# Squares of two RMS norms kept in fp32 and added in pairs before the sum over partitions

## What was changed

The squares go in fp32 into a buffer for one pair, which is the upper half of the buffer of normed blocks (hyM, hyF); VectorE adds the pair into one bf16 block of the lower half (MA, FA), and TensorE sums four blocks in place of eight. The third and later squares wait for the add that frees the pair's buffer. PERIOD is ordered anew; in FIRST and LAST the adds are put between the steps that were there. The final norm (ZS, ZN) stays as it was.

```diff
+    sqM = hyM[:, 4:8, :].rearrange("p (h k) t -> p h (k t)", h=2).bitcast(F32)
+    sqF = hyF[:, 4:8, :].rearrange("p (h k) t -> p h (k t)", h=2).bitcast(F32)
...
         def MN(t, s):
             pst = take(MBANK[t, "MN", 0], s_mrs, 2 * t + 1)
-            for k in range(KC):
-                e.wait_ge(s_msq, 8 * t + k + 1)
-                i_ = mm(pst[:], onesD[:], hyM[:, k, :], k == 0, k == KC - 1)
+            for k in range(KC // 2):
+                e.wait_ge(s_msp, 4 * t + k + 1)
+                i_ = mm(pst[:], onesD[:], hyM[:, k, :], k == 0, k == KC // 2 - 1)
...
-                e.wait_ge(s_fsq, 8 * t + k + 1)
-                i_ = mm(pst[:], onesD[:], hyF[:, k, :], k == 0, k == KC - 1)
+            for k in range(KC // 2):
+                e.wait_ge(s_fsp, 4 * t + k + 1)
+                i_ = mm(pst[:], onesD[:], hyF[:, k, :], k == 0, k == KC // 2 - 1)
...
-            i_ = act(hyM[:, k, :], x_res[:, k, tile_slice(t)], AF.Square)
+            if k >= 2:
+                e.wait_ge(s_msp, 4 * t + k // 2)
+            i_ = act(sqM[:, k % 2, :], x_res[:, k, tile_slice(t)], AF.Square)
...
-            act(hyF[:, k, :], x_res[:, k, tile_slice(t)], AF.Square)._wait_ge(s_xw, 8 * t + k + 1).then_inc(s_fsq, 1)
+            if k >= 2:
+                e.wait_ge(s_fsp, 4 * t + k // 2)
+            act(sqF[:, k % 2, :], x_res[:, k, tile_slice(t)], AF.Square)._wait_ge(s_xw, 8 * t + k + 1).then_inc(s_fsq, 1)
...
+        def MA(t, i):
+            tt(hyM[:, i, :], sqM[:, 0, :], sqM[:, 1, :], ALU.add)._wait_ge(s_msq, 8 * t + 2 * i + 2).then_inc(s_msp, 1)
+
+        def FA(t, i):
+            tt(hyF[:, i, :], sqF[:, 0, :], sqF[:, 1, :], ALU.add)._wait_ge(s_fsq, 8 * t + 2 * i + 2).then_inc(s_fsp, 1)
```

The end of PERIOD, which holds the squares of the mixer norm, before and after:

```diff
-    AHn PPf5 In14 PPf6 In15 PPf7 Um0 Um1 SQn1 In16 Um2 In17 Um3 In18 Um4 In19 In20 Um5 Um6 In21 In22 In23 Um7 Um8
-    Um9 MSp0 Um10 Um11 MSp1 Um12 MSp2 MSp3 Um13 MSp4 Um14 MSp5 Um15 Um16 Um17 MSp6 Um18 Um19 Um20 MSp7 Um21 MNp
+    IUn In13 PPf4 PPf5 In14 SQn1 PPf6 PPf7 SVn1 AHn In15 Um0 In16 Um1 In17 Um2 In18 In19 Um3 In20 Um4 In21 Um5
+    In22 Um6 In23 MSp0 Um7 Um8 MSp1 MAp0 Um9 MSp2 Um10 MSp3 Um11 MAp1 Um12 MSp4 Um13 Um14 MSp5 Um15 MAp2 Um16 MSp6
+    Um17 MSp7 MAp3 Um18 Um19 Um20 Um21 MNp
```

More of the change, by code:

```diff
@@ L55 @@
 FIRST = """
[L56 to L65, removed]
+    MSm0 MSm1 MAm0 MSm2 MSm3 MAm1 MSm4 MSm5 MAm2 MSm6 MSm7 MAm3 MNm MRm MHm0 MHm1 MHm2 MHm3 MHm4 MHm5 MHm6 MHm7
@@ new lines @@
+    DERm Im0 Im1 RCm0 Im2 Im3 RCm1 Im4 RUm0 Im5 Im6 RCm2 RUm1 Im7 Im8 Im9 SVm0 RUm2 Im10 Im11 SVm1 Im12 Gm0 GSm0
+    Gm1 GSm1 Gm2 GSm2 AHm IUm SQm0 SQm1 LFm0 LFm1 LFm2 SGm0 SGm1 SGm2 Qm QRm YSm Im13 Im14 Im15 EGm0 EGm1 EGm2
+    Im16 Im17 Im18 KGm0 KGm1 Im19 Im20 KGm2 Im21 Im22 Im23 Tm0 KTm0 Sm0 Tm1 KTm1 PMm0 Nm0 Nm1 Tm2 KTm2 MSn0 Sm1
+    MSn1 MAn0 PMm1 MSn2 Pm0 Pm1 MSn3 MAn1 MSn4 Nm2 Nm3 REm0 MSn5 MAn2 MSn6 Sm2 Xm0 MSn7 MAn3 PMm2 Nm4 Nm5 MNn RXm
+    RBm Xm1 Pm2 Pm3 HSm0 HSm1 MRn REm1 MHn0 MHn1 MHn2 MHn3 MHn4 MHn5 MHn6 MHn7 Hm0 Hm1 HRm0 HRm1 In0 Xm2 HSm2 In1
@@ new lines @@
+    Hm2 HRm2 In2 RMm YHm0 In3 YHm1 YHm2 RSm In4 Rm RRm In5 In6 YRm In7 Om0 Om1 FSm0 Om2 RCn0 FSm1 FAm0 Om3 Om4
+    FSm2 RCn1 Om5 FSm3 FAm1 FSm4 Om6 FSm5 FAm2 RUn0 FSm6 Om7 FSm7 FAm3 RCn2 FRm In8 RUn1 FNm SVn0 FHm In9 RUn2 Gn0
+    SVn1 GSn0 Gn1 IUn GSn1 Gn2 AHn GSn2 In10 In11 SQn0 In12 In13 SQn1 In14 Um0 In15 Um1 In16 In17 Um2 In18 Um3
+    In19 Um4 In20 Um5 In21 Um6 In22 Um7 In23 Um8 MSp0 Um9 MSp1 MAp0 Um10 Um11 MSp2 Um12 MSp3 MAp1 Um13 Um14 MSp4
+    Um15 MSp5 MAp2 Um16 Um17 MSp6 Um18 MSp7 MAp3 Um19 Um20 Um21 MNp
@@ L66 @@
 """
 PERIOD = """
[L69 to L73, removed]
@@ L74 @@
-    RCn2 PGf0 PGSf0 PGSf1 PGf1 FHm FNm FSm7 FRm In8 RUn1 In9 PGf2 PGSf2 PGf3 PGSf3 PGSf4 PGf4 GSn0 SVn1 GSn1 Gn0
-    PGf5 Gn1 PGSf5 RUn2 PGf6 PGf7 Gn2 SQn0 PGSf6 PGSf7 PPf0 GSn2 In10 PPf1 In11 PTf PPf2 In12 PPf3 IUn In13 PPf4
-    AHn PPf5 In14 PPf6 In15 PPf7 Um0 Um1 SQn1 In16 Um2 In17 Um3 In18 Um4 In19 In20 Um5 Um6 In21 In22 In23 Um7 Um8
-    Um9 MSp0 Um10 Um11 MSp1 Um12 MSp2 MSp3 Um13 MSp4 Um14 MSp5 Um15 Um16 Um17 MSp6 Um18 Um19 Um20 MSp7 Um21 MNp
+    Df0 UEf LFm0 Df1 MRn SGm0 MHn0 LFm1 SGm1 LFm2 SGm2 Df2 KGm0 Df3 PMm0 MHn1 Df4 EGm0 Sm0 KGm1 EGm1 EGm2 KGm2 Tm0
@@ new lines @@
+    Df5 Nm0 MHn2 Tm1 KTm0 Tm2 MHn3 Qm Df6 MHn4 KTm1 MHn5 MHn6 KTm2 QRm PMm1 MHn7 YSm Sm1 Pm0 REm0 PMm2 Df7 Pm1 RXm
+    REm1 Df8 Df9 Nm1 Nm2 Sm2 YHm0 Nm3 Xm0 Pm2 HSm0 Pm3 RBm Xm1 HSm1 In0 RMm Df10 HRm0 Hm0 Nm4 In1 YHm1 Df11 HRm1
+    HSm2 Hm1 RSm Nm5 Df12 Xm2 YHm2 In2 In3 HRm2 RRm Hm2 Df13 Rm YRm In4 HPf0 RCn0 In5 RUn0 FSm0 HPf1 Df14 Om0 In6
+    Om1 RCn1 FSm1 HPf2 Om2 Df15 HPf3 Om3 In7 HPf4 FAm0 FAm1 Om4 Om5 FSm2 Om6 HPf5 FSm3 Om7 HPf6 FSm4 FAm2 RCn2
+    FSm5 PGf0 HPf7 PGSf0 FSm6 FAm3 PGf1 FSm7 FNm PGSf1 FHm SVn0 FRm In8 RUn1 In9 PGSf2 PGf2 PGf3 PGSf3 PGSf4 PGf4
@@ L78 @@
+    GSn0 Gn0 PGf5 GSn1 PGSf5 Gn1 RUn2 PGf6 PGf7 Gn2 SQn0 PGSf6 PGSf7 GSn2 In10 PPf0 PPf1 PTf In11 PPf2 PPf3 In12
+    IUn In13 PPf4 PPf5 In14 SQn1 PPf6 PPf7 SVn1 AHn In15 Um0 In16 Um1 In17 Um2 In18 In19 Um3 In20 Um4 In21 Um5
+    In22 Um6 In23 MSp0 Um7 Um8 MSp1 MAp0 Um9 MSp2 Um10 MSp3 Um11 MAp1 Um12 MSp4 Um13 Um14 MSp5 Um15 MAp2 Um16 MSp6
+    Um17 MSp7 MAp3 Um18 Um19 Um20 Um21 MNp
 """
@@ L84 @@
     Df11 Xm2 Df12 RSm Hm2 YHm0 HRm2 YHm1 Df13 RRm Rm Df14 YHm2 YRm Df15 ZXa0 ZXa1 ZXa2 ZXa3 ZXa4 ZXa5 ZXa6 ZXa7
[L85 to L92, removed]
+    Om0 HPf0 Om1 FSm0 HPf1 Om2 HPf2 FSm1 FAm0 HPf3 Om3 FSm2 Om4 HPf4 FSm3 FAm1 Om5 HPf5 FSm4 HPf6 Om6 FSm5 FAm2
+    HPf7 FSm6 FSm7 Om7 FAm3 PGf0 PTf PGf1 PGSf0 FRm FNm FHm PGSf1 PGSf2 PGf2 PGf3 PGSf3 PGf4 PGSf4 PGSf5 PGf5
+    PGSf6 PGSf7 PGf6 PGf7 PPf0 PPf1 PPf2 PPf3 PPf4 PPf5 PPf6 PPf7 Um0 Um1 Um2 ZSb0 Um3 ZSb1 Um4 ZSb2 Um5 ZSb3 Um6
+    ZSb4 Um7 ZSb5 Um8 ZSb6 Um9 ZSb7 Um10 Um11 Um12 ZNb Um13 ZSc0 Um14 ZSc1 Um15 ZSc2 Um16 ZSc3 Um17 ZSc4 Um18 ZSc5
+    Um19 ZSc6 Um20 ZSc7 Um21 UEm ZRb Dm0 ZXb0 Dm1 ZXb1 ZXb2 Dm2 ZXb3 ZXb4 Dm3 ZXb5 ZXb6 ZNc Dm4 ZXb7 ZRc Dm5 ZXc0
+    HPm0 Dm6 ZXc1 ZXc2 HPm1 Dm7 ZXc3 HPm2 Dm8 ZXc4 ZXc5 HPm3 Dm9 ZXc6 ZXc7 Dm10 Dm11 HPm4 Dm12 HPm5 Dm13 Dm14 HPm6
+    Dm15 HPm7 PGm0 PGm1 PGSm0 PGSm1 PGSm2 PGm2 PGm3 PGSm3 PGm4 PGSm4 PGSm5 PGm5 PGSm6 PGSm7 PGm6 PTm PGm7 PPm0
+    ZSd0 PPm1 ZSd1 PPm2 ZSd2 PPm3 ZSd3 PPm4 ZSd4 PPm5 ZSd5 PPm6 ZSd6 PPm7 ZSd7 ZNd ZRd ZXd0 ZXd1 ZXd2 ZXd3 ZXd4
+    ZXd5 ZXd6 ZXd7
 """
@@ L292, in _build @@
     s_msq = sem("m_square")
+    s_msp = sem("m_square_pair")
     s_mrs = sem("m_rstd")
@@ L325, in _build @@
     s_fsq = sem("f_square")
+    s_fsp = sem("f_square_pair")
     s_frs = sem("f_rstd")
@@ L1108, in dve_program @@
         start()
-        run({"DER": DER, "MH": MH, "I": I, "RC": RC, "SV": SV, "SG": SG, "YS": YS, "KG": KG, "PM": PM, "RE": RE, "IU": IU, "RM": RM,
+        run({"DER": DER, "MA": MA, "FA": FA, "MH": MH, "I": I, "RC": RC, "SV": SV, "SG": SG, "YS": YS, "KG": KG, "PM": PM, "RE": RE, "IU": IU, "RM": RM,
              "YH": YH, "YR": YR, "O": O, "FH": FH, "U": U, "UE": UE, "D": Dn, "PP": PP, "ZX": ZX})
```

## The computation

```python
def rmsnorm(x, gain):
    xf = x.astype(jnp.float32)
    y = xf * lax.rsqrt(jnp.mean(xf * xf, axis=-1, keepdims=True) + EPS)
    return (y * gain.astype(jnp.float32)).astype(x.dtype)
...
    for i in range(DEPTH):
        h = rmsnorm(x, norm_mix_gain[i])
        z = h @ w_in[i]
...
        x = x + y @ w_out[i]
        x = x + conv_ffn(rmsnorm(x, norm_ffn_gain[i]), ffn_w_up[i], ffn_conv_w[i], ffn_w_down[i])
        gate = jax.nn.sigmoid((x @ ple_w_gate[i]).astype(jnp.float32))
        x = x + (gate * (p[i] @ ple_w_proj[i]).astype(jnp.float32)).astype(dt)
    return rmsnorm(x, final_norm_gain)
```

## Baseline

| | |
|---|---|
| time, median of 3 runs | 1708.42 us (1708.19 to 1709.37) |
| profiled execution, its own time | 1707.97 us |
| its span on the slowest core | 1706.8 us |
| PE busy | 1618.5 us (95%) |
| DVE busy | 1249.1 us (73%) |
| ACT busy | 1061.9 us (62%) |
| chain that ended last, PE's share | 88% |
| mean DMA share of q0, the weights | 85.1% |
| granted TensorE clock, slices 4 to 39 of 40 | 9 tenths or more of full speed |
| DVE busy from 800 to 820, 820 to 840 us, of 20 us each | 18.77 us, 19.35 us |

### Its profile

How to read it: one execution, slowest core, us unless ns; L and a number is a source line. 1 busy time by engine, 2 the same in 40 slices (tenths; PEclk the granted TensorE clock), 3 DMA queues, 4 the chain that set the end, 5 groups by cost and what they waited for, 6 DMA issues and landing times.

```text
span 1706.8 us, 27885 instructions; the slowest of 8 cores (1701.7 to 1706.9 us)
## 1 busy us (share of the span) xinstructions
PE 1618.5 (95%) x9226; PEld 762.0 (45%) x9392; DVE 1249.1 (73%) x2207; ACT 1061.9 (62%) x2023; POOL 259.2 (15%) x486
## 2 busy tenths in 40 slices
PE   5789999999999999999999999999999999989995
PEld 2333444444444444444444444444444444433442
DVE  4476798668976698666986679856896669758943
ACT  4756685557646586466755667465764667656723
POOL 1001111111111111211111111111111111111110
PEclk9979999999999999999999999999999999999998
DMA  8956989999889898998989998897987989699895
GB/s 176 159 111 105 154 141 174 151 149 149 142 129 156 136 165 126 141 165 127 154 125 151 152 147 140 136 152 135 163 134 121 161 135 165 109 175 155 132 184 130
DMA packets 79881, 247.96 MB, mean 145 GB/s; under 512 B 8448, under 2 KB 11136, under 8 KB 79744
## 3 DMA queue, kind: packets, MB, share of 16 engines
q0 software_dynamic: 70432, 229.01, 85.1%
q1 hardware_dynamic: 9312, 17.15, 3.4%
HBM read 466.72 MB, written 8.39 MB: 278 GB/s over the span
## 4 chain that ended last, share of the span: by engine, by line
PE 88%; DMA 4%; ACT 3%; DVE 3%; issue 2%; POOL 0%; SPq 0%; DVEq 0%; ACTq 0%; POOLq 0%
PE ps_accF L380 40%; PE ps_accM L380 27%; PE ps_po L380 21%; DMA sb_wbf<-w 2%; DMA sb_a_buf<-w 1%; DVE sb_x_res L853 1%; ACT sb_rA L595 1%; DVE sb_fbuf L853 1%; ACT L595 1%; DMA sb_x_res<-x 0%; ACT sb_fbuf L595 0%; ACT sb_hyF L595 0%; DVE ps_po L850 0%; ACT sb_rC L595 0%; DVE sb_x_res L850 0%
## 5 line engine op out<-in xcount | busy, mean ns | idle before, releaser
L853 DVE SCALAR_TENSOR_TENSOR sb_fbuf<-sb_fbuf,sb_par 128x512 bf16<-128x512 bf16 x704 | 510.2, 747 | 82.4 <-ACT sb_fbuf L595 69.3
L1128 POOL DMA_DIRECT2D sb_wbf<-w x464 | 247.9, 536 | 1399.9 <-PE ps_accM L380 581.0
L380 PE MATMUL ps_accF<-sb_a_buf,sb_wbf 128*128 128x512 bf16 x1798 | 413.5, 379 | 11.7 <-issue 2.8
L380 PE MATMUL ps_accM<-sb_hyM,sb_wbf 128*128 128x512 bf16 x1318 | 314.7, 384 | 18.1 <-DMA sb_wbf<-w 8.4
L380 PE MATMUL ps_accF<-sb_hyF,sb_wbf 128*128 128x512 bf16 x1371 | 317.8, 380 | 2.7 <-DVE sb_x_res L850 0.7
L380 PE MATMUL ps_po<-sb_hyF,sb_wbf 128*128 128x512 bf16 x1382 | 315.7, 379 | 1.4
L380 PEld LDWEIGHTS ps_accF<-sb_a_buf,sb_wbf 128*128 128x128 bf16 x1856 | 177.0, 98 | 221.1 <-issue 14.8
L380 PEld LDWEIGHTS ps_accF<-sb_hyF,sb_wbf 128*128 128x128 bf16 x1408 | 138.0, 98 | 168.1 <-issue 3.3
L380 PEld LDWEIGHTS ps_po<-sb_hyF,sb_wbf 128*128 128x128 bf16 x1408 | 137.5, 98 | 164.5
L380 PEld LDWEIGHTS ps_accM<-sb_hyM,sb_wbf 128*128 128x128 bf16 x1344 | 130.6, 98 | 179.5 <-issue 31.9
L595 ACT ACTIVATE sb_fbuf<-ps_po 128x512 bf16<-128x512 f32 x176 | 103.3, 593 | 92.8 <-PE ps_po L380 92.7
(11 more groups left out here) (125 smaller groups left out, 1683.8 us busy)
## 6 DMA issues: line engine op xcount, KB each, us to landing
sb_wbf<-w POOLq DMA_DIRECT2D x336, 512.0 KB, 10.9
sb_wbf<-w POOLq DMA_DIRECT2D x128, 352.0 KB, 6.1
out<-sb_x_res SPq DMA_DIRECT2D x32, 256.0 KB, 14.2
sb_x_res<-x SPq DMA_DIRECT2D x3, 2048.0 KB, 22.7
sb_a_buf<-w POOLq DMA_DIRECT2D x8, 512.0 KB, 16.1
sb_x_res<-x SPq DMA_DIRECT2D x8, 256.0 KB, 7.4
sb_a_buf<-p POOLq DMA_DIRECT2D x8, 256.0 KB, 13.3
sb_wgt<-w_gates POOLq DMA_DIRECT2D x2, 192.0 KB, 11.7
```

The costliest lines, as they stand in the source:

```text
L380: return e.matmul(out, lhsT, rhs, start=start, stop=stop, skip_group_check=skip)
L853: return e.scalar_tensor_tensor(out=out, in0=in0, scalar=scalar, in1=in1, op0=op0, op1=op1)
L1128: e.dma_start(out=wbf[sl][:, 0:n], in_=src).then_inc(s_wld[sl], 16)
```

## Timing with the edit

New time over old: 1.0030, so close to no change.

| | before | after |
|---|---|---|
| time, median of 7 runs | 1709.17 us (1708.18 to 1709.73) | 1713.90 us (1713.19 to 1715.20) |
| ratio to before, 95% interval | | 1.0030 (1.0018 to 1.0042) |
| chain that ended last, share of PE | 88% | 84% |
| chain, share of DVE | 3% | 6% |

The kernel became 4.7 us slower; the prediction was 1697 us. The page of after, on its slowest core (core 5): the span, the busy engines, and the shares by engine of the chain of waits that ended last. The ratios in this document are taken against the kernel before as timed beside each variant, without executions that a lower clock on one die slowed, so they need not be the quotients of the medians.

A forecast was written before the change was run, and what follows sets the result against it. TensorE was taken to set the time in the steady periods. From 1709.17 us, 13.8 us came off for 64 matmuls, less 2 to 3 us for turn-taking and small waits: 1697 us, between 1692 and 1706 us.

The forecast's parts named there:

- 13.8 us off for 64 matmuls fewer: Sums over the partitions on TensorE: four matmuls fewer in two norms of eight tiles, 0.216 us each, saving 13.8 us.
- The steady work: Steady periods: TensorE sets the time through back-to-back matmuls; eight sums take 1.73 us, 0.216 us each.
- The fear of the other side: Up-projection: 2.3 us of adds overrun 0.5 us of slack by 1.8 us in each of seven; slower 0.10.
- The prediction's other case, 1712 us: Seven up-projections overrun by 13 us in all, plus the start and some pair-buffer stalls, giving 1712 us; slower 0.10.
- the 2 to 3 us given back: Allowance against the saving: squares and adds in turn through one pair buffer, and small waits from the new order.
- 1 to 2 us at the start: Start: with a single buffer for a pair, squares and adds go in turn, which may cost 1 to 2 us.
- the adds of the feed-forward norm fall where VectorE has room: Feed-forward norm: most of its pair adds were said to fall where VectorE has room; no size given.
- spare time per step: Up-projection on VectorE: some 0.2 us spare per step; 14 steps give back about 2.8 us against 2.3 us of adds.

## Afterwards

### Why the prediction was wrong

The kernel became 4.7 us slower, chiefly because of one norm of one tile: the second tile's mixer norm, whose squares and pair adds fall into the first tile's mixers, where TensorE has no earlier tile's work. With that norm alone put back to eight bf16 squares the kernel took 1708.7 us in place of 1713.9 us.

The prediction took 13.8 us off for 64 matmuls fewer, gave 2 to 3 us back for waits, and came to 1697 us.

**The steady work was read rightly.** A sum of four blocks takes 0.86 us in place of 1.73 us, 0.216 us per matmul, as forecast, and 64 matmuls less are 13.8 us. The fear of the other side, that the adds overrun VectorE's spare time in the up-projection and hold the down-projection up by 1.8 us, did not come true: the 55 matmuls there still run in 11.87 us without a gap, and VectorE's group of three long operations shrinks from 2.28 to 2.08 us while it catches up. The prediction's other case, 1712 us, rested on that overrun; that it lies near the measured 1713.9 us is chance.

**The step that failed is the 2 to 3 us given back** for the squares and adds that go in turn (1 to 2 us at the start) and for small waits of the new order. This term was far too small: set against the 13.8 us, 18.5 us were lost in the medians (1713.9 against 1709.2 us). By stretches of the profiled executions:

- *The first tile, 9.5 us* (6.0 us slower where 16 matmuls less should have given 3.5 us). This is the main cause. The squares of the second tile's mixer norm are made here, and ScalarE had to give up its run of eight squares (4.25 us) for four turns with VectorE, with waits of 0.82, 0.82 and 4.05 us, the last behind the mixers' recurrence on VectorE. The inverse root came 6.0 us later, counted from the first square, and the second tile's input projection late with it. With that one norm put back to eight bf16 squares, and everything else as changed, this stretch took 6.3 us less, though it has four matmuls more. The prediction set 1 to 2 us of this price at the start. At the start of the program none came: the first input projection starts at 18.9 us against 19.0 us before. The price stood later in the fill of the pipeline, where ScalarE, VectorE and TensorE wait for each other and no earlier tile's matmuls cover it. Setting the recurrence behind the adds there took ScalarE's long wait away and gave nothing back, since TensorE then waited 8.24 us for the recurrence in place of 4.3 us, so that one place in the order is not the whole cause. That the pairs of this norm cost the time is shown; how much of it is the single buffer and how much the adds' own work on VectorE stays open. The first tile's feed-forward norm has a smaller share: TensorE waited 1.9 us for its last two adds.
- *The steady periods, 1.3 us each* (0.43 us faster where 1.73 us were due). The prediction said that the adds of the feed-forward norm fall where VectorE has room. It has room, but an add must also be there in time: the last one stood behind a convolution of 3.1 us, and TensorE waited 1.03 us for it, more than the 0.86 us that this sum saved. A new wait of 0.2 us and one grown by 0.1 us make up the rest. With the convolution moved behind the add, and nothing else changed, the kernel took 1708.9 us and the period 0.83 us less.
- *The end, 2.9 us.* One more such wait is in it, and with the convolution moved this stretch took 1.7 us less. The rest was not isolated and stays open. The granted clock shows no difference there at two decimals: its mean from 1440 to 1680 us is 0.99 on all cores before and after.

With the second tile's mixer norm and the first tile's feed-forward norm put back and the convolution moved, the kernel took 1700.6 us, 0.9947 of before (0.9932 to 0.9961). So most of the gain is there once these losses are gone: 8.7 us of the 12.1 us that the 56 matmuls still left out should give. That the new order was itself to blame is excluded: with the new order and the old sums the kernel took 1708.8 us, 1.0002 of before.

### What to carry to other kernels

When work goes from the engine that sets the time to one that has spare time, look at the few microseconds around each consumer: what stands ahead of the new operation in its engine's order, and when its inputs are ready. Busy shares and spare time per step did not show it here. And look at the fill of the pipeline separately, since a handover in turns between two engines through one buffer, which the up-projection covered here in the steady periods, stood there in full.

### What was not expected of the hardware

One turn of ScalarE to VectorE and back costs ScalarE 0.82 us of idle time beside the work, of which the add is 0.69 us; so a buffer for one pair stretches eight squares from 4.25 us to 7.04 us even where no long work stands ahead of the adds (four times 1.15 us and three waits of 0.82 us, with the recurrence set behind the adds).

TensorE's granted clock, whose levels are 1.2 and 2.4 GHz, fell at another time: from 1440 to 1520 us it was 0.98 on every core after and 1.00 before, and from 1520 to 1600 us 0.98 on every core before and 1.00 on six of eight after. So on six cores a short piece at the lower level moved from between 1530 and 1550 us to between 1470 and 1480 us. On the two others (2 and 5) one was added: there the clock is 0.83 from 1470 to 1480 us and again from 1540 to 1550 us. In the first tile, from 20 to 140 us, it was 0.84 on every core after, 0.87 to 0.90 before and 0.87 to 0.89 with the second tile's mixer norm put back: where TensorE waited more for the norm it also ran longer at the lower level. On core 5 the granted clock from 90 to 110 us was 0.50, which is 1.2 GHz, after; before, it was 0.67 from 90 to 100 us and 0.81 from 100 to 110 us. Of the 6.0 us of the first stretch, 5.3 us (the mean of six cores) were there by the first multiplication of the norm on VectorE; what the clock cost after that point was not isolated.
